# Own queries and gates projected with the weights stationary, gate units later in the ring, and a filled head, in an eight-core hybrid attention block

## The chip, the cores and the metric

The kernel runs on all 8 cores of one Trainium2 chip, four on each of its two dies. Every core computes 64 of the 512 tokens of the output and nothing is exchanged between cores. The metric is device time in microseconds (us) of the slowest core.

## The reference

Cut to what matters here: a residual block of one layer with two kinds of attention side by side.

```python
mod = silu(c) @ w_mod + b_mod;  shift, scale, gate = split(mod, 3)
h = rmsnorm(x, norm_gain) * (1 + scale) + shift              # (512, 1024)
q_a, k_a, v_a, f, g_a, q_b, k_b, v_b, q_i, k_i, w_i, g_b = split(h @ w_in)
y_a = fox_attention(q_a, k_a, v_a, log_sigmoid(f + b_forget))  * silu(g_a)
# each query keeps the 128 keys of highest index score, then ALiBi softmax
y_b = dsa_attention(q_b, k_b, v_b, q_i, k_i, w_i)              * silu(g_b)
out = rmsnorm(x + gate * (concat(y_a, y_b) @ w_out), final_gain)
```

Keys and values are needed for all earlier tokens. The three groups of queries (index `qi`, first attention `qa`, second `qb`) and the two groups of gates (`ga`, `gb`) are needed for the core's own 64 tokens alone. Each group has 512 features.

## The kernel before

All arithmetic is in f32 precision. Large products are made of float32r operands, each value being a high part and a low part: `w_hi` and `w_lo` for weights, `h_hi` and `h_lo` for the normalised input. The weights come in 45 units of 128x1024 f32 (512 KB), in the order of the table `ORDER`: 8 units `first` (keys, index key, forget logits), `qi` 4, then `v0` (values of the first attention), `qa`, `qb`, `v1`, `k7`, `ga`, `gb`, and 8 units `out`. ScalarE copies a unit to its high part (`split_hi`, L440), VectorE or GpSimd subtracts to get the low part (`split_lo`, L717 or L417), in place of the raw unit.

Raw units lie in a ring of 8 places (`RING`, `RAW`). SyncE alone issues the loads, in ring order: entry e is loaded once the unit or gate piece of entry e-8 has been used. Between the weight units stand 8 pieces of the modulation weights (`("g", n)`), also 512 KB each, which VectorE reduces to the output gate (`gate_sum`, L711). `GATE_BEHIND` says which weight unit each piece follows.

TensorE runs a list written out by hand, and so do ScalarE and VectorE; each engine takes its list in order and waits on semaphores. Before the list stands a head: c is broadcast, the square sums of x are made (L1027), the inverse norm is broadcast (L1037), and `keep_warm(n)` puts n products of ones (128x128, plain f32, two records each in the trace, L1013) in the gaps.

A query or gate group is made by four `own_unit(n, m)`. The stationary operand is 128 columns of `h_hi`: the own 64 tokens' high parts, and beside them the own low parts. The moving operand is 512 columns of weight, low and then high. So a group is 16 products of 128x512 (L1096), and comes out with tokens on partitions: rows 0 to 63 from the high parts, 64 to 127 from the low ones. The rows are then added and turned:

```python
a.activation(qrow[0:OWN, :], bank[pj_bank[n]][OWN:P, :], ACT.Copy)         # group_copy
v.tensor_tensor(qrow[0:OWN, :], bank[pj_bank[n]][0:OWN, :], qrow[0:OWN, :], ALU.add)  # group_sum
ins = t_.transpose(bank[turned_bank[n]][...], qrow[0:OWN, j * P:(j + 1) * P], ident)  # own_transpose, 4 times
a.activation(q_t[:, n, :, :], bank[turned_bank[n]][...], ACT.Copy, scale=Q_SCALE)     # queries
```

For `qi` the addition and the turn are one plain f32 product with the matrix `twin` (L1107). `index`, `logits` and `values` are the attention products, `transposes` turns the probabilities (L1197), `value_tile` makes values (L1129), `key_part` the last key tile (L1146), `out_part` the output projection (L1232). Top-k on VectorE is 16 rounds (`topk_round`), followed by `selected`, whose mask the second attention's logits need.

Of the kernel before, what the change touches and what calls it, by code (L numbers as in the profile page):

```python
# [14 lines left out]
P = 128  # L15
# [56 lines left out]
GATE_BEHIND = {W_NO["v0", 1]: [0], W_NO["qa", 1]: [1], W_NO["qa", 3]: [2], W_NO["v0", 2]: [3], W_NO["v0", 3]: [4],  # L72
               W_NO["qb", 1]: [5], W_NO["v1", 0]: [6], W_NO["v1", 1]: [7]}
# [17 lines left out]
def build(nc, c_in, x_in, mod_t, gate_t, w_units, x_own, final_gain, out):  # L91
    ctx = ExitStack()
    with ctx:
# [54 lines left out]
        qrow, a_q, _ = sb("qrow", [P, SEQ])  # L148
# [87 lines left out]
        s_qc = sem("own_group_copied")  # L236
        s_qr = sem("own_group_summed")
        s_qt = sem("own_group_transposed")
# [57 lines left out]
        turned_bank = [T_BANK, T_BANK, 4, 4, 1]  # L296
# [134 lines left out]
        def _(act):  # L431
# [85 lines left out]
            def group_copy(n):  # L517

                used(act, groups[n], 3)
                if n == 0:  # L520
                    act.wait_ge(s_sel, 1)
                    a.activation(qrow[:, :], bank[pj_bank[n]][:, :], ACT.Copy).then_inc(s_qc, 1)
                else:
                    act.wait_ge(s_qt, n)
                    a.activation(qrow[0:OWN, :], bank[pj_bank[n]][OWN:P, :], ACT.Copy).then_inc(s_qc, 1)

            def queries(n):
                act.wait_ge(s_qt, n + 1)
                a.activation(q_t[:, n, :, :], bank[turned_bank[n]][:, 0:4 * OWN].rearrange("p (j i) -> p j i", j=4),
                             ACT.Copy, scale=Q_SCALE if n else 1.0).then_inc(s_qry, 1)  # L530
# [27 lines left out]
            def gate_tanh(n):  # L558
                act.wait_ge(s_qt, 4 + n)
                if n:  # L560
                    act.wait_ge(s_gt, n)
                a.activation(g_th[:, :, :], bank[turned_bank[3 + n]][:, 0:4 * OWN].rearrange("p (j i) -> p j i", j=4),
                             ACT.Tanh, scale=0.5).then_inc(s_gth, 1)
# [13 lines left out]
            first_copy()  # L577
            split_hi(10)
            split_hi(11)
            keys_copy(3)  # L580
            own_low()
            split_hi(12)
            keys_copy(0)
            keys_copy(1)
            keys_copy(2)
            keys_copy(4)
            keys_copy(5)
            group_copy(0)
            keys_copy(6)
            split_hi(13)  # L590
            index_keys()
            queries(0)
            split_hi(14)
            split_hi(15)
            relu(0)
            relu(1)
            split_hi(16)
            split_hi(17)
            relu(2)
            relu(3)  # L600
            forget_soft()
            group_copy(1)
            split_hi(18)
            queries(1)
            split_hi(19)
            split_hi(20)
            split_hi(21)
            soft(0)
            values_copy(0, 0)
            split_hi(22)  # L610
            soft(1)
            split_hi(23)
            probs_copy(0)
            values_copy(0, 1)
            values_copy(0, 2)
            split_hi(24)
            split_hi(25)
            values_copy(0, 3)
# [3 lines left out]
            group_copy(2)  # L622
            split_hi(29)
            soft(2)
            values_copy(1, 0)
            split_hi(30)
            probs_copy(1)
            split_hi(31)
            values_copy(1, 1)
            soft(3)  # L630
            split_hi(32)
            split_hi(33)
            split_hi(34)
            values_copy(1, 2)
            values_copy(1, 3)
            queries(2)
            keys_copy(7)
            probs_copy(2)
            split_hi(35)
            mask_copy()  # L640
            soft(4)
            soft(5)
            probs_copy(3)
            split_hi(36)
            split_hi(37)
            soft(6)
            probs_copy(4)
            split_hi(38)
            split_hi(39)
            group_copy(3)  # L650
            split_hi(40)
            split_hi(41)
            probs_copy(5)
            gate_tanh(0)
            soft(7)
            group_copy(4)
            probs_copy(6)
            y_hi(0)
            split_hi(42)
            gate_tanh(1)  # L660
            split_hi(43)
            probs_copy(7)
            y_hi(1)
            split_hi(44)
            y_hi(2)
# [17 lines left out]
        def _(dve):  # L683
# [116 lines left out]
            def group_sum(n):  # L800

                dve.wait_ge(s_qc, n + 1)
                v.tensor_tensor(qrow[0:OWN, :], bank[pj_bank[n]][0:OWN, :], qrow[0:OWN, :], ALU.add).then_inc(s_qr, 1)
# [22 lines left out]
            def gate_mul(n):  # L826
                dve.wait_ge(s_gth, n + 1)
                v.scalar_tensor_tensor(out=g_t[:, 4 * n:4 * n + 4, :], in0=g_th[:, :, :], scalar=1.0,
                                       in1=bank[turned_bank[3 + n]][:, 0:4 * OWN].rearrange("p (j i) -> p j i", j=4),
                                       op0=ALU.add, op1=ALU.mult).then_inc(s_gt, 1)  # L830
# [57 lines left out]
            selector()  # L888
# [4 lines left out]
            mask_front()  # L893
            weight_columns()
            forget_in()
            slopes()
            split_lo(W_NO["v0", 1])
            gate_sum(0)
            accumulate(0)
            accumulate(1)  # L900
            gate_sum(1)
            accumulate(2)
            accumulate(3)
            split_lo(W_NO["qa", 1])
            split_lo(W_NO["qa", 3])
            forget()
            gate_sum(2)
            group_sum(1)
            score_rows()
            topk_round(0)  # L910
            gate_sum(3)
            mask_logits(0)
            mask_logits(1)
            topk_round(1)
            topk_round(2)
            topk_round(3)
            gate_sum(4)
            invert(0)
            invert(1)
            topk_round(4)  # L920
            mask_logits(2)
            mask_logits(3)
            split_lo(W_NO["qb", 1])
# [3 lines left out]
            topk_round(5)  # L927
            gate_sum(6)
            gate_sum(7)
            topk_round(6)  # L930
            topk_round(7)
# [4 lines left out]
            group_sum(2)  # L936
            topk_round(12)
            topk_round(13)
            topk_round(14)
            topk_round(15)  # L940
            split_lo(W_NO["ga", 1])
            invert(2)
            invert(3)
            selected()
# [4 lines left out]
            invert(4)  # L949
            invert(5)  # L950
            widen_gate()
            split_lo(W_NO["gb", 3])
            mask_logits(6)
            invert(6)
            split_lo(W_NO["out", 1])
            group_sum(3)
            mask_logits(7)
            gate_mul(0)
            y_gate(0)
            group_sum(4)  # L960
            invert(7)
            y_lo(0)
            split_lo(W_NO["out", 3])
            split_lo(W_NO["out", 5])
            gate_mul(1)
            y_gate(1)
            y_lo(1)
            y_gate(2)
            split_lo(W_NO["out", 7])
            y_lo(2)  # L970
# [36 lines left out]
        def _(pe):  # L1007
# [69 lines left out]
            def own_unit(n, m):  # L1077
# [23 lines left out]
            def own_transpose(n):  # L1101

                if n == 0:
                    pe.wait_ge(s_qc, 1)
                    pe.wait_ge(s_twin, 4)
                    for j in range(4):
# [240 lines left out]
            transposes(7)  # L1347
            out_pair(0)
            out_pair(1)
            values(7)  # L1350
            out_pair(2)
            out_pair(3)

# [81 lines left out]
```

## Time and profile before

| | us |
|---|---|
| median of 2 runs | 181.8 (181.03 to 182.58) |
| time of the profiled execution | 182.43 |
| span of its slowest core, core 3 | 180.6 |
| spans of the 8 cores | 170.7 to 180.6 |
| TensorE products busy on core 3 | 166.6 (92%) |
| TensorE weight loads busy | 130.2 (72%) |
| VectorE, ScalarE, GpSimd busy | 142.0, 104.1, 57.7 |

The span runs from the first to the last instruction of a core; the execution's own time is 1.8 us longer. In the trace a product (PE) and the load of its stationary operand (PEld) are separate records. They overlap, and products overlap each other, so that neither a busy time nor the duration of a record is what it costs in a stream: the distance from start to start is.

### The profile page before, as it was taken

What the parts mean: (1) busy time and instruction counts of PE and PEld (TensorE: products, weight loads), DVE (VectorE), ACT (ScalarE), POOL (GpSimd) and SP (SyncE); (2) the same over time, 40 slices, a digit from 0 to 9 for tenths busy, and PEclk for the clock granted to TensorE, in tenths of its full rate; (3) what the DMA queues carried; (4) which work ended last, traced back from release to release, by engine and by line L of the source; (5) the groups of instructions that cost most, each with busy time, mean ns of one, the idle gap of its engine ahead of it and who ended that gap; (6) DMA issues with size and microseconds to landing.
All of it is one profiled execution on the core that took longest, in us unless ns stands there. A gap on an engine that the chain in (4) does not pass through costs nothing.

```text
span 180.6 us, 2446 instructions; the slowest of 8 cores (170.7 to 180.6 us)
## 1 busy us (share of the span) xinstructions
PE 166.6 (92%) x880; PEld 130.2 (72%) x880; DVE 142.0 (79%) x234; ACT 104.1 (58%) x153; POOL 57.7 (32%) x41
## 2 busy tenths in 40 slices
PE   7998999999999999999759999999999999949950
PEld 4698877888888888668417877788887658638840
DVE  0458499999998697699999756999999867638672
ACT  2754544555555697976154546425793677497340
POOL 6500000000000042550069155009968055654511
PEclk9997899999999999999956999999999999999995
DMA  5899999999997329503897076499918099991001
GB/s 172 218 303 301 326 354 318 345 338 340 330 336 267 136 58 341 186 0 121 308 374 218 25 236 231 129 231 293 345 54 196 36 270 270 312 289 26 4 0 58
DMA packets 10253, 39.25 MB, mean 217 GB/s; under 512 B 1153, under 2 KB 1153, under 8 KB 9346
## 3 DMA queue, kind: packets, MB, share of 16 engines
q1 hardware_dynamic: 10242, 39.10, 67.9%
q8 instruction: 7, 0.11, 0.3%
q14 instruction: 4, 0.03, 0.1%
HBM read 38.83 MB, written 0.26 MB: 217 GB/s over the span
## 4 chain that ended last, share of the span: by engine, by line
PE 71%; DMA 16%; issue 3%; DVE 3%; ACT 3%; SPq 1%; POOL 0%; POOLq 0%; ACTq 0%
PE bank L1129 25%; PE bank L1064 18%; DMA raw<-w_units 10%; DMA x_all<-x_in 6%; PE bank L1096 5%; PE bank L1232 4%; PE bank L1146 3%; PE bank L1072 3%; PE bank L1186 2%; PE bank L1213 2%; PE bank L1197 2%; PE bank L1013 2%; DVE mod_in L700 1%; PE bank L1161 1%; PE bank L1181 1%
## 5 line engine op out<-in xcount | busy, mean ns | idle before, releaser
L417 POOL TENSOR_TENSOR w_lo<-raw,w_hi 128x1024 fp32r<-128x1024 f32 (+1 forms) x18 | 45.1, 2516 | 106.5 <-ACT w_hi L440 106.3
L440 ACT ACTIVATE w_hi<-raw 128x1024 fp32r<-128x1024 f32 x40 | 41.8, 1057 | 25.5 <-DMA raw<-w_units 25.4
L717 DVE TENSOR_TENSOR w_lo<-raw,w_hi 128x1024 fp32r<-128x1024 f32 (+1 forms) x24 | 29.3, 1237 | 3.2 <-ACT w_hi L440 2.4
L1129 PE MATMUL bank<-w_lo,h_hi 128*128 128x512 f32 x64 | 26.2, 409 | 0.0
L1129 PE MATMUL bank<-w_hi,h_lo 128*128 128x512 f32 x64 | 25.4, 397 | 0.0
L1129 PE MATMUL bank<-w_hi,h_hi 128*128 128x512 f32 x64 | 25.3, 396 | 0.0
L700 DVE CUSTOM_DVE_ANT_0 mod_in<-mod_in,c_act,x_all 128x1024 f32<-128x1024 f32 x16 | 20.0, 1280 | 0.1
L1129 PEld LDWEIGHTS bank<-w_lo,h_hi 128*128 128x128 f32 x64 | 12.4, 193 | 5.5 <-issue 3.1
L1096 PE MATMUL bank<-w_lo,h_hi 128*128 128x512 f32 x40 | 16.0, 400 | 0.0
L1096 PE MATMUL bank<-w_hi,h_hi 128*128 128x512 f32 x40 | 15.6, 390 | 0.0
L711 DVE CUSTOM_DVE_ANT_0 raw<-raw,c_act,x_all 128x1024 f32<-128x1024 f32 x8 | 14.4, 1804 | 0.4 <-DMA raw<-gate_t 0.4
L472 ACT ACTIVATE h_hi<-x_all,mod_c 128x512 fp32r<-128x512 f32 x8 | 6.5, 816 | 13.7 <-DVE mod_c L705 12.0
L1064 PE MATMUL bank<-h_hi,w_hi 128*128 128x512 f32 x56 | 14.1, 394 | 0.3 <-ACT h_hi L472 0.2
L1129 PEld LDWEIGHTS bank<-w_hi,h_hi 128*128 128x128 f32 x64 | 12.3, 192 | 2.7
L1013 PE MATMUL bank<-ones 128*128 128x128 f32 x66 | 13.3, 380 | 1.0 <-POOL ones L393 1.0
L1013 PEld LDWEIGHTS bank<-ones 128*128 128x128 f32 x66 | 12.3, 285 | 2.5 <-issue 1.5
L1129 PEld LDWEIGHTS bank<-w_hi,h_lo 128*128 128x128 f32 x64 | 12.3, 193 | 2.4
L1064 PE MATMUL bank<-h_hi,w_lo 128*128 128x512 f32 x56 | 13.9, 390 | 0.0
L1064 PE MATMUL bank<-h_lo,w_hi 128*128 128x512 f32 x56 | 13.8, 389 | 0.0
L1064 PEld LDWEIGHTS bank<-h_hi,w_hi 128*128 128x128 f32 x56 | 10.4, 188 | 2.9 <-ACT h_hi L472 0.8
L1064 PEld LDWEIGHTS bank<-h_hi,w_lo 128*128 128x128 f32 x56 | 10.5, 188 | 2.2
L1064 PEld LDWEIGHTS bank<-h_lo,w_hi 128*128 128x128 f32 x56 | 10.5, 188 | 2.2
(159 smaller groups left out, 282.8 us busy)
## 6 DMA issues: line engine op xcount, KB each, us to landing
raw<-w_units SPq DMA_DIRECT2D x40, 512.0 KB, 8.1
mod_in<-mod_t SPq DMA_DIRECT2D x7, 1024.0 KB, 16.9
raw<-gate_t SPq DMA_DIRECT2D x8, 512.0 KB, 5.0
raw_late<-w_units SPq DMA_DIRECT2D x4, 512.0 KB, 8.8
x_all<-x_in SPq DMA_DIRECT2D x2, 512.0 KB, 6.5
mod_in<-mod_t SPq DMA_DIRECT2D x2, 512.0 KB, 11.7
x_all<-x_in SPq DMA_DIRECT2D x1, 544.0 KB, 3.8
x_all<-x_in SPq DMA_DIRECT2D x2, 256.0 KB, 9.9
```

Source lines behind the costliest of these rows:

```text
L417: g.tensor_tensor(lo_of(w)[:, c], raw_of("w", w)[:, c], hi_of(w)[:, c].bitcast(F32), ALU.subtract)\
L440: a.activation(hi_of(w), raw_of("w", w), ACT.Copy).then_inc(s_whi, 1)
L472: a.activation(h_hi[:, k, 0:SEQ], xt[:, k, :], ACT.Identity, scale=mod_c[:, 2, k:k + 1], bias=mod_c[:, 0, k:k + 1]).then_inc(s_hhi, 1)
L700: v.tensor_tensor_reduce(m, m, c_act[:, :], 0.5, sm[:, b:b + 1], ALU.mult, ALU.add, mod_c[:, which, k:k + 1]).then_inc(s_mm, 1)
L711: v.tensor_tensor_reduce(m, m, c_act[:, :], 0.5, sm[:, S_GATE + n:S_GATE + n + 1], ALU.mult, ALU.add, gate_c[:, n:n + 1]).then_inc(s_gs, 1)
L717: v.tensor_tensor(lo_of(w)[:, c], raw_of("w", w)[:, c], hi_of(w)[:, c].bitcast(F32), ALU.subtract)\
L1013: t_.matmul(bank[b][:, 0:P], ones[:, :], ones[:, :], start=True, stop=True)
L1064: ins = t_.matmul(bank[t][:, :], w[:, t * P:(t + 1) * P], h[:, k, 0:SEQ], start=(k == 0 and n == 0), stop=False)
L1072: ins = t_.matmul(bank[t][:, :], w[:, t * P:(t + 1) * P], h[:, k, 0:SEQ], start=False, stop=(n == 2))
L1096: ins = t_.matmul(bank[pj_bank[n]][:, :], h_hi[:, kk, OWN_AT:SEQ + OWN], src[:, k * SEQ:(k + 1) * SEQ], start=(kk == 0 and i == 0), stop=( ...
L1129: ins = t_.matmul(bank[j][:, :], h[:, kk, j * P:(j + 1) * P], src[:, k * SEQ:(k + 1) * SEQ], start=(kk == 0 and n == 0), stop=(kk == KC - ...
L1232: ins = t_.matmul(bank[b][:, 0:width], y_t[:, p, :], src[:, c0:c0 + width], start=(p == 0 and n == 0), stop=(p == PAIRS - 1 and n == 1))
```

## The change

`own_unit` swaps the operands. For each of 8 chunks of the input and each of 4 tiles of 128 features, the weight tile is stationary and the own columns of `h_hi` move: `w_hi` against 128 columns (high and low parts of the tokens), `w_lo` against the 64 high columns alone. A group is then 64 products, each with a stationary operand of its own, and comes out with features on partitions. The product of two low parts is left out. `own_transpose` goes (all 5), and so do `group_copy`, `group_sum` and `queries`; in their place ScalarE copies the low-part columns (`low_copy`) and VectorE adds them to the high ones in one instruction that writes `q_t` or the new `g_f` (`join`). The gate pieces move later in the ring. The head gets more `keep_warm`, otherwise placed. The lists of all three engines are written out anew around this.

```diff
-GATE_BEHIND = {W_NO["v0", 1]: [0], W_NO["qa", 1]: [1], W_NO["qa", 3]: [2], W_NO["v0", 2]: [3], W_NO["v0", 3]: [4],
-               W_NO["qb", 1]: [5], W_NO["v1", 0]: [6], W_NO["v1", 1]: [7]}
+GATE_BEHIND = {W_NO["v0", 2]: [0], W_NO["v0", 3]: [1], W_NO["qb", 1]: [2], W_NO["v1", 0]: [3], W_NO["qb", 3]: [4],
+               W_NO["v1", 1]: [5], W_NO["v1", 2]: [6], W_NO["v1", 3]: [7]}
...
+            def low_copy(n):
                 used(act, groups[n], 3)
...
+                if n:
+                    act.wait_ge(*((s_qry, n) if n < 4 else (s_gj, 1)))
+                a.activation(half_f[:, :, :], bank[pj_bank[n]][:, :].rearrange("p (j i) -> p j i", j=4)[:, :, OWN:P],
+                             ACT.Copy, scale=Q_SCALE if n in (1, 2) else 1.0).then_inc(s_qc, 1)
...
+            def join(n):
                 dve.wait_ge(s_qc, n + 1)
...
+                v.scalar_tensor_tensor(out=q_t[:, n, :, :] if n < 3 else g_f[:, n - 3, :, :],
+                                       in0=bank[pj_bank[n]][:, :].rearrange("p (j i) -> p j i", j=4)[:, :, 0:OWN],
+                                       scalar=Q_SCALE if n in (1, 2) else 1.0, in1=half_f[:, :, :],
+                                       op0=ALU.mult, op1=ALU.add).then_inc(s_qry if n < 3 else s_gj, 1)
...
-            keep_warm(11)
+            keep_warm(12)
+            pe.wait_ge(s_sq, 4)
+            keep_warm(3)
             pe.wait_ge(s_sq, 6)
-            keep_warm(4)
+            keep_warm(3)
+            pe.wait_ge(s_acc, 4)
+            keep_warm(2)
...
                 if k == 0:
-                    keep_warm(1)
+                    keep_warm(2)
             ins.then_inc(s_ss, 1)
-            keep_warm(7)
+            keep_warm(5)
...
-                    for i, src in enumerate((lo_of(w), hi_of(w))):
-                        ins = t_.matmul(bank[pj_bank[n]][:, :], h_hi[:, kk, OWN_AT:SEQ + OWN],
-                                        src[:, k * SEQ:(k + 1) * SEQ],
-                                        start=(kk == 0 and i == 0), stop=(kk == KC - 1 and i == 1))
+                    for t in range(4):
+                        c = slice(k * SEQ + t * P, k * SEQ + (t + 1) * P)
+                        t_.matmul(bank[pj_bank[n]][:, t * P:(t + 1) * P], hi_of(w)[:, c], h_hi[:, kk, OWN_AT:SEQ + OWN],
+                                  start=(kk == 0 and t == 0), stop=False, skip_group_check=True)
+                        ins = t_.matmul(bank[pj_bank[n]][:, t * P:t * P + OWN], lo_of(w)[:, c], h_hi[:, kk, OWN_AT:SEQ],
+                                        start=False, stop=(kk == KC - 1), skip_group_check=True)
...
             index_fold()
-            own_transpose(1)
+            value_tile(0, 2, 0)
             logits(0)
```

What stands in a row on TensorE where the `qa` group ends. Before: the last products of the group, the fold of the index scores (L1253), the turn of `qa` (L1112), and the first logits (L1181, L1186).

```order
136 L1096 MATMUL bank<-w_lo,h_hi 128x512
137 L1096 MATMUL bank<-w_hi,h_hi 128x512
138 L1096 MATMUL bank<-w_lo,h_hi 128x512
139 L1096 MATMUL bank<-w_hi,h_hi 128x512
140 L1253 MATMUL bank<-idx_acc,twin 64x512
141 L1112 MATMUL bank<-ident,qrow 128x64 x4
142 L1181 MATMUL bank<-bias_f,sel 128x512 x2
143 L1186 MATMUL bank<-keys,q_t 64x512 x4
```

The same place on TensorE in the changed kernel: 128 and 64 columns in turn (L1093, L1095), the fold (L1236), and a value tile (L1112 there) ahead of the logits (L1164 there).

```order
231 L1093 MATMUL bank<-h_hi,w_hi 128x128
232 L1095 MATMUL bank<-h_hi,w_lo 128x64
233 L1093 MATMUL bank<-h_hi,w_hi 128x128
234 L1095 MATMUL bank<-h_hi,w_lo 128x64
235 L1236 MATMUL bank<-idx_acc,twin 64x512
236 L1112 MATMUL bank<-w_lo,h_hi 128x512
237 L1112 MATMUL bank<-w_hi,h_lo 128x512
238 L1112 MATMUL bank<-w_hi,h_hi 128x512
239 L1112 MATMUL bank<-w_lo,h_hi 128x512
240 L1112 MATMUL bank<-w_hi,h_lo 128x512
241 L1112 MATMUL bank<-w_hi,h_hi 128x512
242 L1164 MATMUL bank<-bias_f,sel 128x512 x2
```

The turn is gone, and six products of 128x512 lie between the fold and the logits. `v0` unit 2 is the unit that this value tile uses.

SyncE's loads around it, before: row 23 ends with `v0` unit 0 and 1 (after the `qi` units), then gate piece 0, `qa` 0 and 1, piece 1, `qa` 2 and 3, piece 2, and in row 29 `v0` unit 2.

```order
23 L359 DMA raw<-w_units 128x1024 [waits weight_units_used] x6
24 L359 DMA raw<-gate_t 128x1024 [waits weight_units_used]
25 L359 DMA raw<-w_units 128x1024 [waits weight_units_used] x2
26 L359 DMA raw<-gate_t 128x1024 [waits weight_units_used]
27 L359 DMA raw<-w_units 128x1024 [waits weight_units_used] x2
28 L359 DMA raw<-gate_t 128x1024 [waits weight_units_used]
29 L359 DMA raw<-w_units 128x1024 [waits weight_units_used]
```

The same place on SyncE in the changed kernel: row 23 goes on through all `qa` units and `v0` unit 2.

```order
23 L358 DMA raw<-w_units 128x1024 [waits weight_units_used] x11
24 L358 DMA raw<-gate_t 128x1024 [waits weight_units_used]
25 L358 DMA raw<-w_units 128x1024 [waits weight_units_used]
26 L358 DMA raw<-gate_t 128x1024 [waits weight_units_used]
27 L358 DMA raw<-w_units 128x1024 [waits weight_units_used] x2
28 L358 DMA raw<-gate_t 128x1024 [waits weight_units_used]
```

`v0` unit 2 moves from ring entry 21 to entry 18, so that it waits for the use of `qi` unit 2 where it waited for `v0` unit 1.

On TensorE at the end of the last group, before: the last four products of `gb`, then transposes, values, the broadcast of the output gate (L1259), and the turn of `gb`.

```order
374 L1096 MATMUL bank<-w_lo,h_hi 128x512
375 L1096 MATMUL bank<-w_hi,h_hi 128x512
376 L1096 MATMUL bank<-w_lo,h_hi 128x512
377 L1096 MATMUL bank<-w_hi,h_hi 128x512
378 L1197 MATMUL bank<-ident,probs 128x128 x4
379 L1213 MATMUL bank<-pt,vv 64x64 x8
380 L1259 MATMUL bank<-ident,gate_w 128x128 x4
381 L1112 MATMUL bank<-ident,qrow 128x64 x4
382 L1213 MATMUL bank<-pt,vv 64x64 x16
383 L1197 MATMUL bank<-ident,probs 128x128 x4
```

The same place in the changed kernel (L1196 values, L1180 transposes, L1215 output projection there):

```order
610 L1093 MATMUL bank<-h_hi,w_hi 128x128
611 L1095 MATMUL bank<-h_hi,w_lo 128x64
612 L1196 MATMUL bank<-pt,vv 64x64 x16
613 L1180 MATMUL bank<-ident,probs 128x128 x4
614 L1196 MATMUL bank<-pt,vv 64x64 x8
615 L1180 MATMUL bank<-ident,probs 128x128 x4
616 L1215 MATMUL bank<-w_lo_late_56,y_t 128x512
```

The values of pair 6 (row 614) now follow the transposes of pair 6 (row 613) with nothing between, and the gate broadcast has moved behind the first output unit.

## Rows read from the trace of the kernel before

**Rows 1.** Cores: the span and the mean granted clock of two of them.
```profile
core 0: 171.0 us, clock 0.985
...
core 3: 180.6 us, clock 0.960
```

**Rows 2.** The page's part 4: shares of the chain that ended last, by engine.
```profile
PE 71%; DMA 16%; issue 3%; DVE 3%; ACT 3%; SPq 1%; POOL 0%; POOLq 0%; ACTq 0%
```

**Rows 3.** Timeline of PE, `qi` group, columns start and duration: second and last product.
```profile
65.73 0.39 PE L1096 MATMUL bank<-w_hi,h_hi 128*128 128x512 f32 x1
...
68.91 0.39 PE L1096 MATMUL bank<-w_hi,h_hi 128*128 128x512 f32 x1
```

**Rows 4.** Weight loads grouped by shape: own group, `qi` turn, transposing turn; mean ns second.
```profile
L1096 PEld LDWEIGHTS bank<-w_hi,h_hi 128*128 128x128 f32 x40 | 7.5, 188 | 1.4
...
L1112 PEld LDWEIGHTS bank<-ident,qrow 64*128 64x128 f32 x16 | 1.3, 138 | 2.0 <-DVE qrow L803 1.3 <-issue 0.5
...
L1107 PEld LDWEIGHTS bank<-twin,qrow 128*128 128x128 f32 x8 | 1.0, 191 | 0.1
```

**Rows 5.** Timeline of PEld: neighbouring loads in the `qi` turn and in the gate broadcast.
```profile
71.07 0.19 PEld L1107 LDWEIGHTS bank<-twin,qrow 128*128 128x128 f32 x1
71.18 0.19 PEld L1107 LDWEIGHTS bank<-twin,qrow 128*128 128x128 f32 x1
...
161.79 0.19 PEld L1259 LDWEIGHTS bank<-ident,gate_w 128*128 128x128 f32 x1
...
162.12 0.19 PEld L1259 LDWEIGHTS bank<-ident,gate_w 128*128 128x128 f32 x1
```

**Rows 6.** Timeline of PE, output projection: first and last of 16 products of 256 columns.
```profile
171.22 0.28 PE L1232 MATMUL bank<-w_lo,y_t 128*128 128x256 f32 x1
...
173.01 0.28 PE L1232 MATMUL bank<-w_hi,y_t 128*128 128x256 f32 x1
```

**Rows 7.** The chain in order of time (start, us, what): the turns of `qi` and `qb`.
```profile
71.23 0.84 PE bank L1107 x8
...
136.31 0.39 PE bank L1112 x4
```

**Rows 8.** The chain in the middle: load of `v0` unit 2, then the copy of the queries.
```profile
84.29 6.22 DMA raw<-w_units
...
91.62 0.39 ACT q_t L529
```

**Rows 9.** Timeline of PE, 87 to 109 us; in brackets the idle time before.
```profile
87.82 1.07 PE L1253 MATMUL bank<-idx_acc,twin 128*64 128x512 f32 x2
89.35 0.46 PE L1112 MATMUL bank<-ident,qrow 64*128 64x64 f32 x4 [0.46 <-DVE qrow L803]
92.15 1.19 PE L1181 MATMUL bank<-bias_f,sel 128*128 128x512 f32 x2 [2.34 <-ACT q_t L529]
...
97.84 0.40 PE L1129 MATMUL bank<-w_lo,h_hi 128*128 128x512 f32 x1
...
107.37 0.61 PE L1181 MATMUL bank<-bias_f,sel 128*128 128x512 f32 x2
...
108.93 0.66 PE L1197 MATMUL bank<-ident,probs 128*128 128x128 f32 x4
```

**Rows 10.** Windows: busy us of each engine, granted clock (0.50), DMA share, GB/s.
```profile
92.00:95.00 3.00, 2.85 (x10) 0.81 (x10) 3.00 (x1) 1.06 (x2) 2.86 (x2) 0.50 1.08 341
```

**Rows 11.** Timeline of ACT and PE, 158 to 161 us.
```profile
158.63 1.06 ACT L440 ACTIVATE w_hi<-raw 128x1024 fp32r<-128x1024 f32 x1 [0.18 <-DMA raw<-w_units]
159.71 0.60 ACT L545 ACTIVATE pt<-bank 128x512 f32<-128x512 f32 x1
...
160.45 0.63 PE L1197 MATMUL bank<-ident,probs 128*128 128x128 f32 x4 [2.73 <-ACT pt L545]
```

**Rows 12.** Timelines of PE and DVE in the head.
```profile
15.36 2.93 PE L1013 MATMUL bank<-ones 128*128 128x128 f32 x14
...
16.58 0.16 DVE L747 SCALAR_TENSOR_TENSOR rstd<-newton,root 128x4 f32<-128x4 f32 x1
```

More of the change, by code:

```diff
@@ L585, in _ @@
             keys_copy(2)
+            first_copy()
+            index_keys()
+            split_hi(13)
             keys_copy(4)
             keys_copy(5)
-            group_copy(0)
             keys_copy(6)
-            split_hi(13)
-            index_keys()
-            queries(0)
+            low_copy(0)
             split_hi(14)
             split_hi(15)
+            split_hi(16)
             relu(0)
             relu(1)
-            split_hi(16)
             split_hi(17)
+            split_hi(18)
             relu(2)
@@ L601, in _ @@
             forget_soft()
-            group_copy(1)
-            split_hi(18)
-            queries(1)
+            low_copy(1)
             split_hi(19)
@@ L893, in _ @@
             mask_front()
+            forget_in()
+            split_lo(W_NO["v0", 1])
+            join(0)
             weight_columns()
[L895 to L898, printed above, removed]
             accumulate(0)
             accumulate(1)
-            gate_sum(1)
             accumulate(2)
             accumulate(3)
+            slopes()
+            gate_sum(0)
             split_lo(W_NO["qa", 1])
@@ L906, in _ @@
             forget()
-            gate_sum(2)
-            group_sum(1)
+            selector()
+            join(1)
+            gate_sum(1)
             score_rows()
             topk_round(0)
-            gate_sum(3)
             mask_logits(0)
-            mask_logits(1)
             topk_round(1)
             topk_round(2)
+            mask_logits(1)
             topk_round(3)
-            gate_sum(4)
             invert(0)
             invert(1)
-            topk_round(4)
+            split_lo(W_NO["qb", 1])
+            gate_sum(2)
+            gate_sum(3)
             mask_logits(2)
             mask_logits(3)
-            split_lo(W_NO["qb", 1])
+            topk_round(4)
+            invert(2)
+            topk_round(5)
+            gate_sum(4)
+            topk_round(6)
             split_lo(W_NO["qb", 3])
@@ L926, in _ @@
             gate_sum(5)
-            topk_round(5)
+            topk_round(7)
             gate_sum(6)
-            gate_sum(7)
-            topk_round(6)
-            topk_round(7)
             topk_round(8)
@@ L939, in _ @@
             topk_round(14)
+            split_lo(W_NO["ga", 1])
+            gate_sum(7)
+            join(2)
             topk_round(15)
-            split_lo(W_NO["ga", 1])
-            invert(2)
             invert(3)
+            widen_gate()
             selected()
@@ L949, in _ @@
             invert(4)
+            split_lo(W_NO["gb", 3])
             invert(5)
-            widen_gate()
-            split_lo(W_NO["gb", 3])
+            join(3)
             mask_logits(6)
             invert(6)
-            split_lo(W_NO["out", 1])
-            group_sum(3)
-            mask_logits(7)
             gate_mul(0)
             y_gate(0)
-            group_sum(4)
+            mask_logits(7)
+            join(4)
             invert(7)
             y_lo(0)
+            gate_mul(1)
+            split_lo(W_NO["out", 1])
+            y_gate(1)
             split_lo(W_NO["out", 3])
-            split_lo(W_NO["out", 5])
-            gate_mul(1)
-            y_gate(1)
             y_lo(1)
             y_gate(2)
+            split_lo(W_NO["out", 5])
+            y_lo(2)
             split_lo(W_NO["out", 7])
-            y_lo(2)
             def fold(n):
@@ L1292, in _ @@
             value_tile(0, 3, 2)
+            transposes(0)
             value_tile(0, 3, 3)
             logits(1)
-            transposes(0)
-            value_tile(1, 0, 0)
             transposes(1)
@@ L1322, in _ @@
             key_part(3)
+            own_unit(3, 0)
             transposes(2)
+            values(0)
+            values(1)
+            own_unit(3, 1)
             logits(2)
             transposes(3)
-            values(1)
-            own_unit(3, 0)
-            values(2)
-            logits(3)
-            transposes(4)
-            own_unit(3, 1)
             own_unit(3, 2)
@@ L1334, in _ @@
             own_unit(4, 0)
+            transposes(4)
+            values(2)
+            values(3)
+            logits(3)
             own_unit(4, 1)
             own_unit(4, 2)
-            values(3)
             transposes(5)
-            own_transpose(3)
             own_unit(4, 3)
+            values(4)
+            values(5)
             transposes(6)
-            values(4)
-            gate_rows()
-            own_transpose(4)
-            values(5)
             values(6)
@@ L1348, in _ @@
             out_pair(0)
+            values(7)
+            gate_rows()
             out_pair(1)
-            values(7)
             out_pair(2)
```

128 lines of the change are left out of this document (46 added, 82 removed).

## The prediction

> **What bounds the kernel now.** I read the cores first. Core 3 ends the run at 180.6 us, core 0 needs 171.0 [rows 1], so about 10 us of the slowest core are not work that every core has to do. The chain of waits of core 3 is 71% TensorE and 16% DMA [rows 2]. The timeline of TensorE then shows where it is not fed: from the first weight product to the end of the output projection it stands idle three times, 0.46 and 2.34 us around 90 us [rows 9] and 2.73 us before 160.45 [rows 11]. All else is products back to back. So TensorE is the bound, and an edit to its stream counts in full, less what it takes out of those stalls.
>
> What one instruction costs there is the distance between starts. An own product of 512 columns takes (68.91 - 65.73) / 14 = 0.227 us [rows 3], so 0.44 ns a column, and a group of 16 takes 3.63 us.
>
> **The own groups.** This is the large term. A group becomes 64 products with 64 different stationary operands of 128x128, 128 and 64 columns in turn. Their mean of 96 columns would stream in 0.043 us. But a load of 128 stationary columns must go before each, and before the change the trace has streams in which the load is the longer part. In the turn of `qi` 64 columns move against a stationary operand of 128 columns, and the loads stand 0.11 us apart. In the gate broadcast four loads, three distances, take 162.12 - 161.79 = 0.33 us, again 0.11 [rows 5]. Those are plain f32. The own products are float32r, and no stream of float32r narrower than 256 columns is in the trace, so this has to be bounded. The record of a float32r load lasts 188 ns, that of the plain f32 load 191, and that of the transposing load of as many columns 138 [rows 4]: by length the float32r load belongs to the plain one. The products of 256 float32r columns stand (173.01 - 171.22) / 15 = 0.119 us apart [rows 6], which their columns explain by themselves (256 x 0.44 = 0.113), so they cap the load at 0.119 and say nothing of less. Lower end: nothing but columns, 0.043. Upper end: 0.119. I take 0.111, the value of [rows 5], since the length of the record points there.
>
> A group then takes 64 x 0.111 = 7.10 us for 3.63: +3.47, and five groups **+17.4**. Nothing hides it: TensorE has no idle time next to these groups, save before 160.45 (below). With 0.107 it is +16.1, with 0.119 +19.9.
>
> **The turns.** On TensorE the `qi` turn took 0.84 us and one of the four others 0.39 [rows 7]: 0.84 + 4 x 0.39, **-2.4**. On ScalarE and VectorE two copies and a sum become a copy and a join, over 256 columns where there were 512. Both engines gain, neither is the bound, so I count nothing. VectorE's join stands where the sum stood in the chain from the last product to the queries.
>
> **The middle stall.** At 89 us TensorE waits for the sum of `qa` (0.46), turns it, and then waits 2.34 us for ScalarE's copy of the queries [rows 9]. That copy stands behind `split_hi(18)`, and this one behind the load of `v0` unit 2, which was issued at 84.29 and took 6.22 us [rows 8]. The idle time has a second price: the granted clock falls to 0.50 [rows 10], which is 1.2 of 2.4 GHz, and TensorE needs 97.84 - 92.15 = 5.69 us for two bias products, the logits and six value products. With the clock whole the same is 108.93 - 107.37 = 1.56 for the first two [rows 9] and 6 x 0.227 = 1.36, together 2.92, so 2.77 less. In the changed kernel three gate pieces no longer stand ahead of the unit in SyncE's queue, and its ring entry is free when `qi` unit 2 is used, at about 71 us where it was 84.29. The copy and the join of `qa` lie under a value tile of 1.36 us, in which they fit (a copy of 256 columns is 0.39 [rows 8]). So 0.46 + 2.34 + 2.77: **-5.5**. What would be late next is VectorE's list ahead of the join (`forget`, `selector`), but own group `qa` itself has become 3.5 us longer and gives it that time. If the clock price stays, the term is 2.8 smaller.
>
> The gate pieces that left fall on later entries, where the unit eight places behind each waits for its `gate_sum`. VectorE does the same eight sums among the same top-k rounds. TensorE passes these places some 10 us later than before, so I cost the move at nothing. If top-k slipped past `k7`, the mask would be late, and TensorE would pay for it one for one.
>
> **The tail stall.** The 2.73 us before 160.45 end with ScalarE's copy at 159.71, which queues behind the split of an output unit that landed at 158.63 [rows 11]. Its load starts when `ga` unit 0 is used. From there to this point TensorE now has seven own units more to do at +0.87 each, 6 us, and the DMA queue has the same bytes. The stall is covered: **-2.7**. New behind it is row 613 to 614 of the changed order: the values of pair 6 follow the transposes of pair 6 at once, and ScalarE must copy between them, behind a copy of low products, an exponential and a tanh. One copy is 0.60 [rows 11]; with the queue I take **+1.1**.
>
> **The head.** `keep_warm(7)` was issued at 15.36 and TensorE was busy with it for 2.93 us, while the inverse norm was ready at 16.58 + 0.16 [rows 12]: up to 1.3 us late. The change issues five there and one more before, but also five more ahead of the first square sums, at 0.2 to 0.4 us each. Between -1.3 and +1; I take **-0.5**.
>
> Sum: 180.6 + 17.4 - 2.4 - 5.5 - 2.7 + 1.1 - 0.5 = 188.0 us of span. With the 1.8 us outside the span 189.8; the profiled execution was 0.6 above the median, so the **forecast is 189.2 us**. With the other ends of load and head it is 185.5 to 193.5.
>
> **The Trainium skill against the row.** The measured 0.227 us at 512 columns stands in [rows 3]. The Trainium skill, page "TensorE: Matmul & The Clock Gate", section "Back-to-back issue gap", gives for a stream of loads and products about 81 ns at 128 columns and 131 ns at 512. The trace does not agree at 512. By that page's 81 ns, an estimate, a group would be 5.2 us, the five groups +7.8, and the time 179.6.
>
> **Rivals.**
> *The load hides in full.* If a float32r load goes in beside the running product, columns alone count: 64 x 0.043 = 2.7 us a group, five groups -4.4 where I have +17.4, and the tail stall stays, since TensorE is sooner there and the bytes are not: 189.2 - 21.8 + 2.7 is 170, and with other units late by 1 or 2 us **172**. For it: TensorE's products and loads overlap everywhere, and the 256-column stream shows no sign of a load [rows 6]. Against it: the 188 ns record [rows 4] and 0.11 us [rows 5]. It decides below 0.088 us a product, where 320 x (0.111 - 0.088) = 7.4 us bring the sum to 181.8. A middle case, half way between the two ends at 0.081, gives 189.2 - 320 x 0.03 = **180**.
> *The clock falls in the own groups.* With the load as the bound TensorE streams columns for less of its time than now, and before the clock fell around 90 us it had stood idle for 2.34 us. Where the clock was halved, the work took 5.69 for 2.92 us [rows 9]. Five groups are 35.5 us; were a third to a half of them at the lower level, it would be 12 to 18 us more, **203** taken. For it: no stretch of that kind stands in the trace for longer than a microsecond. Against: the loads keep the engine occupied without a break.
> *Narrow float32r runs at the plain rate.* The plain f32 fold of 512 columns takes 1.07 us in two records [rows 9], less the overlap some 0.9, so 1.76 ns a column. A pair of 192 columns is 0.34 us, a group 10.8, five groups +36 for +17.4: **208**. Nothing speaks for it except that the kernel has no float32r product below 256 columns.
> The change does what it says in the order of instructions: turns gone, groups turned by their own products.
>
> **How the numbers follow.** Load-bound 0.62; load hidden in full 0.09; partly hidden 0.09; clock 0.11; plain rate 0.09. The range has to hold 8 in 10: the first case, the partly hidden one from 179 up, and most of the clock case up to 204 make 0.79. What a measurement of this kernel can tell from no change is about 2%, 178.2 to 185.4. Faster takes the full hiding and part of the middle case, and a little for stalls worth more than I saw, 0.14; within 2% the rest of it and the lower edge of the first, 0.13; slower 0.73.
>
> **What the profile after would show.** Right: starts of the L1093 and L1095 products 0.11 us apart, 7.1 us for the `qi` group; no idle time and a whole clock before the first logits; ScalarE's splits in the tail ahead of TensorE; the cores closer together than 10 us. Wrong: a distance of 0.08 or less, a granted clock of 0.50 within a group, or TensorE waiting for masks or gate sums after `k7`.

## The result, and the profile after

The changed kernel takes 199.1 us (median of 11 runs, 197.2 to 201.8), the kernel before 182.55 (median of 10). The ratio is 1.092, 95% interval 1.087 to 1.097: slower, as forecast, by 16.6 us where 7.4 were forecast. The time lies in the stated range, which reaches up to 204; the size does not fit. A ratio here leaves out the runs in a slower state of the chip and those over 1.5% above the fastest of their kernel, while a median is over all runs, so that the two can differ by one or two per cent.

The first view again is that of the cores. All eight are now within 6 us of each other, where there were 10 [rows 1], and the mean granted clock has fallen on every one.

```profile
core 0: 192.8 us, clock 0.945
core 1: 197.6 us, clock 0.921
...
core 5: 192.0 us, clock 0.950
```

The page of the slowest core: the chain of waits by engine, and the granted clock in 40 slices of 4.94 us.

```profile
PE 85%; DMA 4%; DVE 4%; ACT 3%; issue 2%; POOL 0%; POOLq 0%; SPq 0%; DVEq 0%; ACTq 0%
...
PEclk9996999999999966999679999969999995799996
```

The DMA share of the chain went from 16% [rows 2] to 4%. TensorE is the bound throughout: between 60 and 179 us it is not idle once. But in four places behind the head and ahead of the last slice the clock line has a 5, 6 or 7, where before it had one such place. The timeline of TensorE's loads (PEld) at the start of the `qi` group, columns start and duration:

```profile
65.84 0.19 PEld L1095 LDWEIGHTS bank<-h_hi,w_lo 128*128 128x128 f32 x1
65.95 0.19 PEld L1093 LDWEIGHTS bank<-h_hi,w_hi 128*128 128x128 f32 x1
...
68.30 0.19 PEld L1095 LDWEIGHTS bank<-h_hi,w_lo 128*128 128x128 f32 x1
```

(68.30 - 65.84) / 22 = 0.112 us from load to load, for products of 128 and of 64 columns. This answers to [rows 5]. The first product of the same group, and those further on:

```profile
65.40 0.22 PE L1093 MATMUL bank<-h_hi,w_hi 128*128 128x128 f32 x1
...
70.67 0.31 PE L1093 MATMUL bank<-h_hi,w_hi 128*128 128x128 f32 x1
70.81 0.24 PE L1095 MATMUL bank<-h_hi,w_lo 128*128 128x64 f32 x1
70.89 0.39 PE L1093 MATMUL bank<-h_hi,w_hi 128*128 128x128 f32 x1
...
71.26 0.45 PE L1093 MATMUL bank<-h_hi,w_hi 128*128 128x128 f32 x1
71.51 0.36 PE L1095 MATMUL bank<-h_hi,w_lo 128*128 128x64 f32 x1
71.69 0.45 PE L1093 MATMUL bank<-h_hi,w_hi 128*128 128x128 f32 x1
```

A pair took 0.22 us and now takes 0.43. The windows say why (busy us and count of PE, PEld, DVE, ACT, POOL, then the granted clock, the DMA share and GB/s): `qi` group in its first and last part, `qa` group likewise, and a stretch of `ga` and `gb`.

```profile
65.70:70.90 5.20, 5.20 (x49) 5.20 (x48) 3.25 (x5) 4.49 (x8) 0.00 (x0) 1.00 0.62 174
70.90:74.00 3.10, 3.10 (x17) 3.10 (x17) 0.00 (x0) 0.00 (x0) 0.00 (x0) 0.51 0.97 293
90.00:95.00 5.00, 5.00 (x46) 5.00 (x45) 3.73 (x6) 0.00 (x0) 0.00 (x0) 0.99 0.70 208
95.00:98.70 3.70, 3.70 (x19) 3.63 (x19) 0.00 (x0) 0.00 (x0) 0.00 (x0) 0.50 0.70 228
...
163.30:167.00 3.70, 3.70 (x19) 3.70 (x19) 1.14 (x2) 1.66 (x3) 3.59 (x2) 0.50 0.97 317
```

PE is busy without a break in all five, PEld but for 0.07 us, and in three of them the clock is 0.50, 1.2 of 2.4 GHz. It also stays there for a while behind a group and doubles work that had nothing to do with it. The fold of the index scores after the `qa` group took 1.07 us before [rows 9]:

```profile
98.61 1.97 PE L1236 MATMUL bank<-idx_acc,twin 128*64 128x512 f32 x2
```

Summed over windows of 0.5 us between the head and the last output product, the granted clock is 0.50 for 23.9 us on core 1 and for 13.6 to 23.9 us on the eight cores, 19.2 on average. In the kernel before it was 6.7 us on core 3 and nothing on cores 0, 1, 2, 4 and 6. At half the clock half of such time is lost, by this estimate 11.9 us on core 1.

### The profile page after: what moved, and what is told of

The parts are those of the page before. It is cut to its first block, busy times and chain, and to the rows that moved or that the text cites. A ratio compares the mean times of both kernels' runs of the same rounds, so it can differ in the third digit from the quotient of the medians.

```text
span 197.6 us, 2890 instructions; the slowest of 8 cores (192.0 to 197.6 us)
## 1 busy us (share of the span) xinstructions
PE 188.7 (95%) x1104; PEld 156.6 (79%) x1104; DVE 135.0 (68%) x235; ACT 101.9 (52%) x150; POOL 55.6 (28%) x41
## 4 chain that ended last, share of the span: by engine, by line
PE 85%; DMA 4%; DVE 4%; ACT 3%; issue 2%; POOL 0%; POOLq 0%; SPq 0%; DVEq 0%; ACTq 0%
PE bank L1112 25%; PE bank L1059 17%; PE bank L1093 13%; PE bank L1095 8%; DMA x_all<-x_in 4%; PE bank L1215 3%; PE bank L1129 3%; PE bank L1067 3%; PE bank L1196 3%; PE bank L1180 2%; PE bank L1169 2%; DVE sq L721 1%; DVE mod_in L688 1%; PE bank L1004 1%; PE bank L1164 1%
## 5 line engine op out<-in xcount | busy, mean ns | idle before, releaser
L416 POOL TENSOR_TENSOR w_lo<-raw,w_hi 128x1024 fp32r<-128x1024 f32 (+1 forms) x18 | 43.5, 2427 | 128.6 <-ACT w_hi L439 128.5
L1093 PE MATMUL bank<-h_hi,w_hi 128*128 128x128 f32 x160 | 40.7, 325 | 0.0
L1095 PE MATMUL bank<-h_hi,w_lo 128*128 128x64 f32 x160 | 39.3, 263 | 0.0
L1093 PEld LDWEIGHTS bank<-h_hi,w_hi 128*128 128x128 f32 x160 | 33.8, 211 | 1.1 <-issue 0.8
L1095 PEld LDWEIGHTS bank<-h_hi,w_lo 128*128 128x128 f32 x160 | 34.1, 213 | 0.2
L705 DVE TENSOR_TENSOR w_lo<-raw,w_hi 128x1024 fp32r<-128x1024 f32 (+1 forms) x24 | 30.0, 1266 | 3.4 <-ACT w_hi L439 2.6
L1112 PE MATMUL bank<-w_lo,h_hi 128*128 128x512 f32 x64 | 27.6, 431 | 0.0
L1112 PE MATMUL bank<-w_hi,h_lo 128*128 128x512 f32 x64 | 26.4, 412 | 0.0
L1112 PE MATMUL bank<-w_hi,h_hi 128*128 128x512 f32 x64 | 26.1, 408 | 0.0
L1112 PEld LDWEIGHTS bank<-w_lo,h_hi 128*128 128x128 f32 x64 | 12.9, 202 | 6.5 <-issue 3.9
L1112 PEld LDWEIGHTS bank<-w_hi,h_hi 128*128 128x128 f32 x64 | 12.9, 201 | 3.0
L1112 PEld LDWEIGHTS bank<-w_hi,h_lo 128*128 128x128 f32 x64 | 13.0, 203 | 2.4
L1004 PEld LDWEIGHTS bank<-ones 128*128 128x128 f32 x74 | 11.9, 246 | 3.3 <-issue 1.5
L699 DVE CUSTOM_DVE_ANT_0 raw<-raw,c_act,x_all 128x1024 f32<-128x1024 f32 x8 | 10.1, 1276 | 4.6 <-DMA raw<-gate_t 4.6
L1059 PEld LDWEIGHTS bank<-h_hi,w_hi 128*128 128x128 f32 x56 | 10.4, 188 | 2.8 <-ACT h_hi L471 0.7
```

What stands on the lines that cost most here:

```text
L416: g.tensor_tensor(lo_of(w)[:, c], raw_of("w", w)[:, c], hi_of(w)[:, c].bitcast(F32), ALU.subtract)\
L699: v.tensor_tensor_reduce(m, m, c_act[:, :], 0.5, sm[:, S_GATE + n:S_GATE + n + 1], ALU.mult, ALU.add, gate_c[:, n:n + 1]).then_inc(s_gs, 1)
L705: v.tensor_tensor(lo_of(w)[:, c], raw_of("w", w)[:, c], hi_of(w)[:, c].bitcast(F32), ALU.subtract)\
L1004: t_.matmul(bank[b][:, 0:P], ones[:, :], ones[:, :], start=True, stop=True)
L1059: ins = t_.matmul(bank[t][:, :], w[:, t * P:(t + 1) * P], h[:, k, 0:SEQ], start=(k == 0 and n == 0), stop=False)
L1093: t_.matmul(bank[pj_bank[n]][:, t * P:(t + 1) * P], hi_of(w)[:, c], h_hi[:, kk, OWN_AT:SEQ + OWN], start=(kk == 0 and t == 0), stop=False, ...
```

## The experiments

All ratios below are to the kernel before, run on the same chip, with 95% intervals. The runs were spread over three chips, so ratios compare them better than microseconds do.

**The own units alone** (`e1_own_only`): `own_unit`, `low_copy` and `join` of the change, with ring, head and lists of before. All that differs from before in the lists:

```diff
-group_copy(n), own_transpose(n), queries(n), group_sum(n)
+low_copy(n)        # n = 0 behind index_keys
+join(n)            # n = 0 behind weight_columns
```

> The kernel before with the own units of the changed one and nothing else: weights stationary, copy of the low part and join instead of sum, turn and copy; ring, head and lists as before. Theory (stationary loads of 0.111 us set the pace, and the clock falls to half inside the own groups): +17.4 for the loads, about +8 for the clock, -2.4 for the turns, some of the two DMA stalls covered, so 197 to 202 us, as slow as the changed kernel. Rival (the new lists, the later gate pieces or the head cost something themselves): below 193.

208.7 us, ratio 1.144 (1.137 to 1.152): slower still than the whole change, and above the expected 197 to 202. The own units explain all of the loss, and more. The page's clock line of its slowest core, and windows over its last groups:

```profile
PEclk9975799999999976999589999999999965555997
```
```profile
166.00:172.00 6.00, 6.00 (x35) 6.00 (x34) 1.80 (x3) 3.45 (x5) 2.50 (x2) 0.58 0.82 239
172.00:178.00 6.00, 6.00 (x30) 6.00 (x29) 0.00 (x0) 0.00 (x0) 2.31 (x1) 0.50 0.40 130
...
184.00:190.00 6.00, 6.00 (x52) 5.33 (x53) 2.81 (x6) 3.15 (x6) 0.00 (x0) 0.50 0.01 3
```

The clock is at its lower level for 24 us on end, far into the transposes and values, and for 37.5 us in all behind the head. Its lists have six units of `ga` and `gb` on end there. The changed kernel's lists break that row up with values, logits and transposes, and it has 23.9 us of the lower level at most; that the lists are the reason no run shows by itself.

**The rest alone** (`e2_rest_only`): the own units of before, with sum, turn and copy, in the changed kernel's ring, head and lists.

> The changed kernel's ring, head and lists, with the own units of before and their sums, turns and copies put back. Theory: the rest of the change is worth the middle stall and a little of the head, so 176 to 179 us, faster than before. Rival (the rest costs something): 184 or more. A third outcome, 181 to 183, would say that the middle stall of 5.5 us was not on the path of the slowest core.

184.2 us, ratio 1.010 (1.005 to 1.014). The expected gain is not there, and the time stands at the rival's lower edge: the middle stall is gone, and others stand in its place. Two of those on core 6, its slowest:

```profile
109.70 0.50 PE L1100 MATMUL bank<-w_lo,h_hi 128*128 128x512 f32 x1 [2.05 <-DVE l_min L817]
...
156.63 0.69 PE L1116 MATMUL bank<-ident,qrow 64*128 64x64 f32 x4 [2.68 <-DVE qrow L803]
```

**128 columns for the low product too** (`e3_lo_128`):

```diff
-ins = t_.matmul(bank[pj_bank[n]][:, t * P:t * P + OWN], lo_of(w)[:, c], h_hi[:, kk, OWN_AT:SEQ],
+ins = t_.matmul(bank[pj_bank[n]][:, t * P:(t + 1) * P], lo_of(w)[:, c], h_hi[:, kk, OWN_AT:SEQ + OWN],
```

> The changed kernel with the low weight product moving 128 columns (as the high one does) instead of 64; number of stationary loads unchanged. If columns set the pace: 160 products x 64 columns x 0.44 ns = 4.5 us more, 203.6. If the load of 0.111 us sets it and the clock falls all the same: 199, starts still 0.111 us apart. If the load sets it and the clock holds because more columns stream: 190 to 192, with no granted clock of 0.50 inside the own groups.

188.7 us, ratio 1.037 (1.029 to 1.045), against 1.092 for the change: 160 products are twice as wide, and the kernel is 10 us faster, a little below the lowest of the three expected bands, 190 to 192. The products of its `qi` group, its windows there and in `ga` and `gb`, and its clock line:

```profile
67.10 0.28 PE L1095 MATMUL bank<-h_hi,w_lo 128*128 128x128 f32 x1
67.21 0.27 PE L1093 MATMUL bank<-h_hi,w_hi 128*128 128x128 f32 x1
...
73.91 0.27 PE L1093 MATMUL bank<-h_hi,w_hi 128*128 128x128 f32 x1
```
```profile
67.00:74.00 7.00, 7.00 (x64) 6.96 (x64) 3.59 (x6) 4.83 (x9) 0.02 (x1) 1.00 0.69 175
...
150.00:165.00 15.00, 15.00 (x148) 12.41 (x147) 6.60 (x16) 9.80 (x16) 6.68 (x3) 1.00 0.99 320
```
```profile
PEclk9998899999999999999999999999999999999995
```

0.11 us from start to start as before, so the wider product costs nothing, and the clock stays whole between the head and the last output product on all eight cores. This tells all three theories apart: the load sets the pace, and the clock, which fell with 64 columns in every second product, does not fall with 128.

**No low products** (`e4_no_lo`): the same units with the low half of the weights left out, 32 loads a group.

> The changed kernel with the low weight products of the own groups left out (the low half of the weights does not enter queries and gates), 160 loads and 160 x 64 columns less. If loads set the pace: 160 x 0.111 = 17.8 us less, and with the groups half as long much of the clock loss gone too: 173 to 180. If columns set it: 160 x 0.028 = 4.5 us less, 194.6.

182.0 us, ratio 1.009 (0.994 to 1.023), far from the 194.6 that columns would give and just above the expected 173 to 180. The end of the `qi` group on core 6, a row of 19 products:

```profile
65.73 2.29 PE L1093 MATMUL bank<-h_hi,w_hi 128*128 128x128 f32 x19
```

(2.29 - 0.28) / 18 = 0.112 us from product to product: the wide products alone have the pace of the mixed ones, so leaving out every second load halves the group, 3.6 for 7.1 us. The total is not as clean a number. Its interval is also wide. Of the 17 us below the changed kernel a part is the clock, and against `e3_lo_128`, whose clock is whole, only 6.7 are left of the 17.9 that 160 loads are. The timeline tells of waits that come back once TensorE is quick enough:

```profile
107.45 2.20 PE L1093 MATMUL bank<-h_hi,w_hi 128*128 128x128 f32 x16 [2.05 <-DVE l_min L808]
155.49 1.27 PE L1194 MATMUL bank<-pt,vv 128*64 128x64 f32 x32 [1.77 <-DVE g_t L819]
```

The clock is not whole in this run. Inside the `qi` and `qa` groups it did not fall, but on three of the eight cores it went to 0.50 for 3.5 us, some 1.5 to 2 us after the `qi` group and behind a wait of 0.81 us for ScalarE's keys; on core 6 it was so from 109.0 us, behind the first of the two waits above.

**The own units alone, 128 columns** (`e5_own_only_128`): the edit of `e3_lo_128` in `e1_own_only`.

> The kernel before with the turned own units alone (ring, head and lists of before), and the low weight product moving 128 columns instead of 64. The same kernel with 64 took 208.7 us. Theory (with all products 128 wide the granted clock holds in the own groups, and loads of 0.111 us are the whole price): +17.4 for the loads, -2.4 for the turns, stalls of before partly covered, 188 to 193 us, so 16 to 20 less than with 64 columns, with the same number of instructions. Rival (the long row of ga and gb, six units on end, loses the clock all the same): 197 or more.

194.1 us, ratio 1.055 (1.048 to 1.061), 15 us less than with 64 columns, 1 us above the expected band. No core shows a clock of 0.50 between the head and the last output product; core 0, the slowest:

```profile
PEclk9995899999999999999999999999999999999996
```

So the clock is worth 10 us with the changed lists and 15 with the old ones. The lists, ring and head of the change take the ratio from 1.055 to 1.037 beside own units of this kind.

One more thing can be read here. With the ring of before TensorE waits for the `qa` queries on none of the eight cores. Behind the first logits it waits 1.24 or 1.25 us on all of them for the low part of a weight unit, and its clock stays at 1.00 there, where core 3 of the kernel before had 0.50 [rows 10]. On core 0:

```profile
100.00 0.50 PE L1108 MATMUL bank<-w_lo,h_hi 128*128 128x512 f32 x1 [1.25 <-POOL w_lo L416]
```

**96 and 96** (`e9_96_96`): every own product moves 96 columns (128 in the first chunk for the high ones), the same total as 128 and 64; half of the own low parts is left out.

```diff
+m_hi = 96 if kk else P
-t_.matmul(bank[pj_bank[n]][:, t * P:(t + 1) * P], hi_of(w)[:, c], h_hi[:, kk, OWN_AT:SEQ + OWN],
+t_.matmul(bank[pj_bank[n]][:, t * P:t * P + m_hi], hi_of(w)[:, c], h_hi[:, kk, OWN_AT:OWN_AT + m_hi],
...
-ins = t_.matmul(bank[pj_bank[n]][:, t * P:t * P + OWN], lo_of(w)[:, c], h_hi[:, kk, OWN_AT:SEQ],
+ins = t_.matmul(bank[pj_bank[n]][:, t * P:t * P + 96], lo_of(w)[:, c], h_hi[:, kk, OWN_AT:OWN_AT + 96],
```

> The changed kernel with every own product moving 96 columns (128 for the high one of the first chunk), in place of 128 and 64 in turn: the same total of columns, the same loads. Half of the low part of the tokens does not enter the result. If what lets the clock fall is how few columns stream in all: as the changed kernel, 197 to 201 us, granted clock 0.50 in the groups. If it is the products of 64 columns as such: 187 to 191, as with 128 and 128 (188.7).

199.3 us, ratio 1.080 (1.071 to 1.088). The clock falls as in the changed kernel. Windows of its core 0 through the `qi` group:

```profile
65.00:69.00 4.00, 4.00 (x37) 4.00 (x36) 2.10 (x3) 3.27 (x6) 0.00 (x0) 0.95 0.82 259
69.00:73.00 4.00, 4.00 (x21) 3.98 (x20) 0.00 (x0) 0.41 (x2) 0.00 (x0) 0.50 0.75 244
```

It is not the 64-column product as such. The time is in the expected 197 to 201.

**The ring alone, and with the head** (`e6_ring_only`, `e8_ring_head`): the kernel before with the changed `GATE_BEHIND`, and what has to follow from it:

```diff
ScalarE: -group_copy(1) split_hi(18) queries(1)   +split_hi(18) ahead of relu(2), then group_copy(1) queries(1)
VectorE: gate_sum 0 to 7 behind accumulate(3), group_sum(1), qb 1, qb 1, qb 3, topk 6, topk 8, topk 10
TensorE: +value_tile(0, 2, 0) own_transpose(1) value_tile(0, 2, 2) logits(0)
```

> The kernel before with the gate pieces later in the ring as in the change, the eight gate sums moved to fit, the split of v0 unit 2 one place group earlier on ScalarE, and one value tile before and one behind the turn of qa. Own units as before. Theory (the middle stall of 5.5 us is on the path and goes without a new one): 176 to 179 us. Rival (what the stall gives is taken back at the next wait, the tail being bound by the bytes of the last units): 181 to 184.

> The same with the filled head of the change. Theory: the head is worth 0 to 1 us, so 175.5 to 179. Rival: the five more products ahead of the square sums cost up to 1 us: as much slower than the ring alone.

185.2 us, ratio 1.029 (1.020 to 1.037), and 184.0 us, 1.018 (1.009 to 1.027). The ring alone was expected to gain and lies above its rival's 181 to 184 too: it is slower by itself; what the head adds to it can't be told, as the intervals overlap. TensorE no longer waits at 90 us. On core 5 of the ring alone it waits instead:

```profile
112.03 0.57 PE L1129 MATMUL bank<-w_lo,h_hi 128*128 128x512 f32 x1 [3.04 <-ACT vv L555]
144.32 1.19 PE L1181 MATMUL bank<-bias_d,sel 128*128 128x512 f32 x2 [3.64 <-ACT q_t L529]
```

Both are ScalarE copies. In the chain of core 1 loads of weights stand just ahead of these places, for 3.17 us from 111.86 and 5.87 us from 137.36. The gate pieces are bytes that have to come at some time, and moved later they stand ahead of `v1` and `k7`; that they are what makes those loads late is argued from the order and not shown by a run.

**The head alone, and one piece later** (`e7_head_only`, `e10_one_piece`): the change's `keep_warm` in the kernel before; and with it `GATE_BEHIND` shifted by one unit from piece 2 on, `gate_sum(2)` and `(7)` later, and `queries(1)` ahead of `split_hi(18)`.

> The kernel before with the filled head of the change and nothing else. In profiles with the old head 11 of 32 cores had 3.4 to 10.2 us of granted clock 0.50 in the head, with the filled one 3 of 32. Theory (the slowest core is often one of these, and each loses half of that time): 1 to 2 us faster than before, 179.5 to 181. Rival (the cores that lose it are held by the DMA of the first stage anyway, as is the tail): no difference within 0.5%.

> The kernel before with the filled head, gate piece 2 and the following ones one weight unit later in the ring, and ScalarE's copy of the qa queries ahead of the split of v0 unit 2. Theory (the middle stall shrinks to the wait for v0 unit 2 itself): 178 to 180.5. Rival (bytes bound this stretch, the wait goes to the next unit, as with the whole ring change): 181.5 to 184.

Ratios 0.997 (0.991 to 1.004) and 1.003 (0.997 to 1.008). Neither can be told from the kernel before, so of the head the rival holds, and of the shifted piece neither expectation clearly. The medians, 179.4 and 181.2 beside 182.7, lie lower than the ratios say, and the ratios decide. All 12 runs with the filled head lie between 178.5 and 181.1, the 23 of the kernel before between 178.9 and 184.0; whether the head is what spares it the longer ones stays open. No version here is shown to beat the kernel before.

In `e10_one_piece` the wait for the queries fell on cores 0, 1, 3 and 5 to 0.56 us, as expected, and a new one stands behind the logits, for GpSimd's low part of a weight unit. On core 1:

```profile
89.07 0.70 PE L1185 MATMUL bank<-bias_f,sel 128*128 128x512 f32 x2 [0.56 <-ACT q_t L529]
...
92.48 0.50 PE L1133 MATMUL bank<-w_lo,h_hi 128*128 128x512 f32 x1 [1.70 <-POOL w_lo L417]
```

## Why the prediction missed in size, step by step

**The bound.** TensorE's stream counted in full, as said: the cover of the two stalls was used up and the rest came on top. The range of the sum is not what its terms give: with the loads at 0.107 and 0.119 us and the head at -1.3 and +1 it is 187.1 to 193.2 us, where the prediction has 185.5 to 193.5.

**The own groups, +17.4.** Right within a nanosecond a load: 0.112 us where 0.111 was taken from [rows 5], which put it at 0.11, and the reading of the record lengths in [rows 4] held for float32r. `e4_no_lo` has the same 0.112 us with the wide products alone, and `e3_lo_128` shows that the columns are free under the load. The Trainium skill, page "TensorE: Matmul & The Clock Gate", section "LDWEIGHTS (loading the stationary operand)", gives the nanoseconds of a load as its columns divided by 1.2; for 128 columns an estimate from it is 107 ns. The trace agrees within 6 ns from start to start (112 ns), though the record of one load is 0.19 us long. The Trainium skill, page "TensorE: Matmul & The Clock Gate", section "Back-to-back issue gap", gives about 81 ns at 128 columns, which is also the prediction's middle case. The trace does not agree: 112 ns.

The whole sum can be seen on cores that had neither of the two long stalls. Cores 0, 4 and 6 of the kernel before waited 0.46 and 0.56 us at the turn of `qa` and not at all in the tail, and took 170.7 to 171.0 us. The cores of `e3_lo_128` other than core 0, whose clock fell in the head, took 185.0 to 186.7, so 14.0 to 16.0 more. The terms give 17.7 - 2.4 - 1.0 + 0.7 = 15.0.

**The clock: the step that failed.** The forecast sum held the clock whole in the own groups, so it had nothing in it for them. It fell in them, and the prediction had given this 0.11, with the argument that "the loads keep the engine occupied without a break". The loads did so (PEld busy 5.20 of 5.20 us), and the clock fell nonetheless. With 128 columns in every product under the same loads it did not fall. So what was left out is 23.9 us at half speed on the slowest core, 11.9 us, or 10.4 between `e3_lo_128` and the change. With the clock whole the forecast was 189.2, and `e3_lo_128` has 188.7. The rival's own figure, 203, was 4 too high: it took a third to a half of the groups at the lower level, and had nothing for the work behind a group. That the time lies in the range is owed to this rival, for which the range had been drawn up to 204. With the terms as measured (+17.7, -2.4, -5.5, -2.7, +0.7, 0 and 11.9 for the clock) the span would be 200.3 us; it was 197.6, and where the other 2.7 went stays open.

**The turns, -2.4.** Gone from the trace; nothing took their place on TensorE.

**The middle stall, -5.5.** The idle time at 89 us is gone in the changed kernel, and the first logits run at a whole clock (102.70 for 0.46 us in the chain, where L1181 took 1.19 [rows 9]). But in the kernel before the same move costs 2.9% (`e6_ring_only`). And in `e5_own_only_128`, with the ring of before and the longer own groups, the wait for the queries is gone on all cores and 1.25 us are left behind the logits. So most of this term comes with own groups that are 3.5 us longer and with queries that need no turn; the prediction counted it as the ring's. How much the ring adds beside them no run shows by itself. The stall was also not the same on all cores: the wait for the queries was 2.34 us on core 3 and 0.56 on cores 0, 4 and 6.

**The tail, -2.7 and +1.1.** The stall is gone. The new wait is there, at the place named:

```profile
179.72 0.69 PE L1196 MATMUL bank<-pt,vv 128*64 128x64 f32 x16 [0.69 <-ACT pt L537]
```

0.69 us for 1.1.

**The head, -0.5.** The first product of the second chunk starts at 27.18 us on core 1, after 27.27 on core 3 before: nothing. The filled head has fewer cores with a lower clock in it (6 of 64 in eight profiles against 11 of 32 in four), but `e7_head_only` can't show that it matters.

## What to carry to other kernels

Before weights are made stationary for a narrow operand, count the loads: here a product costs the longer of its load (0.11 us for 128 columns) and its columns (0.44 ns each). By an estimate from these two, below some 250 columns every further tile costs a whole load. Then look at the columns under those loads as a second question: filling the free time with real columns (the low part of the tokens, at no cost in time) was worth 10 us here, and the clock fell in rows of products of 128 and 64 or of 96 and 96 columns. Where a stall ends with the landing of bytes, ask where the bytes that are moved out of its way will stand: in the kernel before, the later gate pieces took away the wait at 90 us and brought two others.

## What the hardware showed that was not expected

The granted clock of TensorE fell to 0.50 while neither its loads nor its products paused, 5.5 us into the `qi` group on core 1 (65.40 to 70.89), and did not come back with the end of the group: in `e1_own_only` it stayed down for 24 us, across other work of the usual kind. Why it falls in these rows and holds in those of `e3_lo_128`, no run here shows. More work in the same number of instructions was faster: 188.7 us with 128 columns in 160 products, 199.1 with 64.
